# A dense stage's start, its first unit and the places of its side steps, rearranged

## The chip, the cores and the metric

One NeuronCore of a Trainium2 chip. The metric is the device time of one execution in microseconds, median over the runs; lower is better. Engines: PE (TensorE, products into the banks of PSUM; PEld is its weight loads), DVE (VectorE), ACT (ScalarE), POOL (GpSimd), SP (SyncE, which issues the DMAs).

## What is computed

One layer of a decoder trunk on 256 tokens of width 1024, in float32:

```python
h = rmsnorm(x, g_mix)
proj = h @ w_in                                   # 1024 x 7168, split by columns
y_a = diff_attention(da_q, da_k, da_v, lam, ...)  # 4 heads, two maps each, ALiBi
y_b = hgrn2(hg_q, hg_f, hg_i, hg_g, ...)          # gated linear recurrence, 4 heads
mk, mv = split(rmsnorm(mem, g_mem) @ w_mem_kv)
y_c = cross_attention(ca_q, mk, mv)               # 4 heads
gt = sigmoid(gates)
merged = gt[0] * (y_a @ w_branch[0]) + gt[1] * (y_b @ w_branch[1]) + gt[2] * (y_c @ w_branch[2])
x = x + merged @ w_out
x = x + grouped_moe(rmsnorm(x, g_ffn), ...)       # 16 experts in 4 groups, 2 per token
return rmsnorm(x, g_final)
```

## The kernel before

The work has a dense part (everything up to `merged @ w_out`) and the experts behind it. The dense part is a list of 24 jobs (`JOBS`), made of 21 units (`UNITS`) of 512 weight columns each: job 0 is `hg_f`, 1 `hg_q`, 2 `hg_i`, 3 `hg_g`, 4 to 6 `da_q`, `da_k`, `da_v`, 7 `mv`, 8 `mk`, 9 `ca_q`, 10 and 11 the gates of hg, then the other gates, the branches and `w_out`. A job's weights come in four chunks (a branch's half job: two), numbered g through all jobs.

Full accuracy is kept by splitting: ScalarE rounds a chunk of weights to `w_hi` (L637, `split_chunk`), GpSimd (even chunks) or VectorE (odd ones) makes the rest `w_lo` (L432, `split_rest`), and TensorE adds three products, hi by hi, hi by lo and lo by hi (L942 to L944 where the output is turned, L950 to L952 else). `w_hi` and `w_lo` have four buffers each, so the split of chunk g waits until TensorE has used chunk g - 4. The activations `act_hi`, `act_lo` (x, turned by TensorE at L868, L647 and L1363) and `mem_hi`, `mem_lo` are split in the same way.

Job 0 (L929) begins while x and its weights still arrive: its chunks are loaded one by one, and each chunk's three groups of eight products per group of columns follow the turns of x. Ahead of it TensorE runs `WARM` dummy products (L861) and turns `g_mix` (L863).

Beside the jobs stand short steps. `root` turns the tokens' norm factors into a row (L876) that scales job 0's output; `lam` and `lam_in` compute lambda; `mem_t` turns mem; `mem_root` and `mem_row` do for mem what the mean root of x (`mean_root`) and `root` do for x; `hg_p` 0 to 8 are the levels of the gated recurrence (L980 to L982; each multiplies `qp_t` and `ks_t` on VectorE, L1391 to L1393, then says `hg_ready`); `hg_o`, `hg_n`, `hg_y` read, norm and turn its output (L1343 to L1350 are the root in `hg_n` 1, L1477 is `hg_n` 2 and 3, L1002 is `hg_y`); `da_s` are a head's scores and softmax (L1015 on TensorE, L1549 to L1569 on VectorE, L752 on ScalarE), `da_t` turns them (L1024), `da_o` multiplies by the values and copies bank 7 to `o_da` (L1574); `ca_s`, `ca_t`, `ca_o` are the same for the other attention.

`schedule()` writes one order, `ORDER`, of parts, splits, reads and steps, and each of the four engines runs its own share of every entry in that order; semaphores do the rest. After part (n, q) of a job stands the split of the chunk four ahead, and then the steps. Which steps those are comes from `side_work(n - 1)`, a list by job, dealt out over the job's parts in equal shares; the steps of job 0 and the first of job 1 are written into `schedule()`. The mean root of x runs on VectorE ahead of `ORDER`. Weights of later units are loaded into a ring of four slots, as SP finds that both splitting engines are done with a slot; the first loads of the experts wait for the last dense jobs.

Of the kernel before, what the change touches and what calls it, by code (L numbers as in the profile page):

```python
# [31 lines left out]
ALU = mybir.AluOpType  # L32
# [6 lines left out]
P = 128  # L39
# [3 lines left out]
KT = D // P  # L43
HEADS = 4
# [17 lines left out]
FILL = 7  # L62
WARM = 10

# [27 lines left out]
JOBS = []  # L92
# [16 lines left out]

def side_work(job):  # L110

    work = []
    if job == 1:
        work += [("mem_t", 0), ("mem_t", 1)]  # L120
    if job == 2:
        work += [("mem_squares", 0), ("mem_t", 2), ("mem_t", 3), ("mem_root", 0)]
    if job == 4:
        work.append(("mem_row", 0))
    if 2 <= job <= 8:
        work += [("hg_p", level) for level in HG_STEPS[job - 2]]
    if job in (9, 10):
        work.append(("hg_o", job - 9))
    if job == 10:
        work.append(("hg_n", 0))  # L130
    if job == 11:
        work += [("hg_n", 2), ("hg_n", 3)]
    if 8 <= job < 8 + HEADS:
        work.append(("da_o", job - 8))
    if job == 10:
        work.append(("hg_n", 1))
    if 6 <= job < 6 + HEADS:
        work.append(("da_s", job - 6))
    if 7 <= job < 7 + HEADS:
        work.append(("da_t", job - 7))  # L140
    if 13 <= job < 13 + HEADS:
        work.append(("ca_o", job - 13))
    if 12 <= job < 12 + HEADS:
        work.append(("ca_t", job - 12))
    if 11 <= job < 11 + HEADS:
        work.append(("ca_s", job - 11))
    if job == 11:
        work += [("hg_y", 0), ("hg_y", 1)]
    if job == 12:
        work += [("da_n", 0), ("da_n", 1)]  # L150
    if job == 13:
        work += [("da_n", 2), ("da_n", 3)]
    if job == 16:
        work += [("da_y", 0), ("da_y", 1)]
    if JOBS[job] == ("w_ca", 0):
        work.append(("turn_merge", 0))
    if JOBS[job] == ("w_ca", 1):
        work.append(("turn_merge", 1))
    if JOBS[job][0] == "w_out0":
        work += [("x2_t", 0), ("logits", 0)]  # L160
    return work


def schedule():

    order = []  # L170
    chunks = [(n, q) for n in range(NJ) for q in range(PARTS[n])]
    done = 0
    for n in range(NJ):
        beside = side_work(n - 1) if n else []
        share = -(-len(beside) // PARTS[n])

        early = JOBS[n][0] in BRANCH or JOBS[n][0].startswith("w_out")
        for q in range(PARTS[n]):
            order.append(("part", n, q))
            if q == PARTS[n] - 1 and early:  # L180
                order.append(("read", n, 0))
            if done + 4 < len(chunks):
                order.append(("split", *chunks[done + 4]))
            done += 1
            if (n, q) == (0, 1):
                order.append(("side", "gains", 0))
            if (n, q) == (0, 2):
                order.append(("side", "lam_in", 0))
            if (n, q) == (1, 0):
                order += [("side", "lam", 0), ("side", "root", 0), ("read", 0, 0)]  # L190
            order += [("side", *w) for w in beside[q * share:(q + 1) * share]]
        if not early and n > 0:
            order.append(("read", n, 0))
    return order


def build(nc, x_in, mem_in, g_mix, w_in, da_lambda, da_sub_g, lower, out_g, g_mem, w_mem_kv,
          w_branch, w_out, g_ffn, w_router, router_bias, w_gate, w_up, w_down, g_final, out):
    with ExitStack() as ctx:
# [241 lines left out]
        def _(sp):  # L441
# [10 lines left out]

            sp.dma_start(rows_mix[0:KT, :], g_mix.rearrange("l (k p) -> (l k) p", p=P)).then_inc(mix_loaded, 16)
            for t in range(TT):
# [19 lines left out]

            load_first(0)
            for i, (g, n) in enumerate(((g_mem, KT), (g_ffn, KT), (lower, HEADS))):
                sp.dma_start(rows[KT * i:KT * i + n, :], g.rearrange("l (k p) -> (l k) p", p=P))\
                    .then_inc(rows_loaded, 16)
            for q in range(1, 4):
                load_first(q)  # L480
# [127 lines left out]
        @block.scalar  # L608
        def _(act):
            act.wait_ge(warm_ready, 1)  # L610
            act.activation(warm, warm, ACT.Sigmoid)
# [85 lines left out]
            for what, n, k in ORDER:  # L697
# [14 lines left out]
                elif what == "side":  # L712
                    kind = n
# [144 lines left out]
        def _(pe):  # L858
# [5 lines left out]
            for t in range(TT):  # L864
                pe.wait_ge(x_loaded[t], 16)
                for k in range(KT):
                    c = (k % 2) * SEQ + t * P
                    last = pe.transpose(bank[2 + k // 2][:, c:c + P], x[:, t, k * P:(k + 1) * P], ident[:, :])  # L868
                    if t == TT - 1 and k % 2 == 1:
                        last.then_inc(turned_done, 1)  # L870

            def turn_root(root_of, b, n):
# [18 lines left out]
            def job_part(n, q):  # L891
# [32 lines left out]
                if n == 0:  # L924

                    def rows(w, x_, begin=False, end=False):
                        for i in range(2):
                            for m in range(4):
                                last = pe.matmul(first_out[m], w[:, i, m * P:(m + 1) * P], x_[:, 2 * q + i, :],  # L929
                                                 start=(begin and i == 0), stop=(end and i == 1))  # L930
                        return last

                    pe.wait_ge(turned_read, q + 1)
                    rows(hi, x_hi, begin=(q == 0))
                    pe.wait_ge(rest_read, q + 1)
                    rows(hi, x_lo)
                    pe.wait_ge(lo_ready[g % 2], g // 2 + 1)
                    last = rows(lo, x_hi, end=(q == 3))
                elif u in TURNED:
# [370 lines left out]
        def _(dve):  # L1310
# [64 lines left out]
            for b in range(4):  # L1375
                rest_turned(act_hi, act_lo, 2 * b, 2 + b, b + 1, gain_t[0])
                if b % 2 == 1:
                    split_rest(dve, 0, b)
            dve.wait_ge(squares_done, 2)
            mean_root(ss_x, r_x, r_ready)  # L1380
            def pairs(buf, m):
# [13 lines left out]
            def job_work(n):  # L1395
# [30 lines left out]
                else:  # L1426
                    done = ACT_JOBS.index(n) + 1 if n in ACT_JOBS else 0
                    if u in ROW_SCALED:
                        dve.wait_ge(job_done, n + 1)
                        dve.wait_ge(r_row_ready, 2 if u == "mk" else 1)  # L1430
                        row = r_mem_row if u == "mk" else r_row
                        dst = {"hg_f": f_t, "hg_q": qp_t, "da_q": q_da, "da_k": k_da, "mk": mk_t, "ca_q": q_ca}[u]
                        for h in range(HEADS if n == 0 else 0):
                            last = dve.tensor_tensor(dst[:, h, :], first_out[h], row[:, :], ALU.mult)
                        for i in range(2 if n > 0 else 0):
                            last = dve.tensor_tensor(dst[:, 2 * i:2 * i + 2, :],
                                                     b[i][:, :].rearrange("p (h s) -> p h s", h=2),
                                                     row[:, :].unsqueeze(1).to_broadcast([P, 2, SEQ]), ALU.mult)
# [45 lines left out]
            def side(kind, k):  # L1484
                if kind == "lam":
                    dve.wait_ge(lam_exp, 2)
# [346 lines left out]
```

## Time and profile before

| | |
|---|---|
| median of 3 runs | 527.32 us (526.88 to 528.17) |
| the profiled execution, its span | 528.61 us, 526.8 us |
| PE busy | 501.0 us, 95% |
| DVE, ACT, POOL busy | 260.3, 197.8, 125.4 us (49%, 38%, 24%) |
| HBM | 149 MB, mean 283 GB/s |

The span runs from the first to the last instruction of the profiled execution. A busy matmul is drawn with a modelled end, so neighbours overlap. "idle before" is the time that an engine stood still ahead of an instruction, with the instruction that ended the wait.

### The profile page before, as it was taken

The numbers are of one execution on the slowest core, as the hardware profiler recorded it, in microseconds if no ns is written. First come the engines' busy times: TensorE is split into PE (matmuls) and PEld (weight loads), VectorE is DVE, ScalarE is ACT, GpSimd is POOL, SyncE is SP. The second block draws the span as 40 slices with busy tenths as digits, with TensorE's granted clock in tenths as the row PEclk, the third lists the DMA queues.
The fourth block names the chain that finished last, engine by engine and source line by source line (L and its number), as shares of the span: only waits on it lengthen the run. The fifth ranks groups of instructions, "written<-read, shape, count | busy, mean of one in ns | idle before, by whom it ended". The sixth has DMA issues, their size and how long they took to land.

```text
span 526.8 us, 7351 instructions
## 1 busy us (share of the span) xinstructions
PE 501.0 (95%) x2914; PEld 341.3 (65%) x2914; DVE 260.3 (49%) x465; ACT 197.8 (38%) x314; POOL 125.4 (24%) x119
## 2 busy tenths in 40 slices
PE   7999999998999899999999988999999999999991
PEld 6987799877988788888888853353436343634340
DVE  2878775688556957752762641131322132212135
ACT  4656543434444577755443520121012101210113
POOL 6735353332432535433533000000000000000000
PEclk9999999999999999999999999999999999999997
DMA  8997444444034544359475799999999999999962
GB/s 307 374 349 275 160 160 160 160 160 160 17 145 160 180 175 149 140 172 341 185 311 223 310 368 371 422 422 418 419 422 420 418 424 421 418 422 422 418 269 85
DMA packets 38161, 149.27 MB, mean 283 GB/s; under 512 B 3661, under 2 KB 4073, under 8 KB 26473
## 3 DMA queue, kind: packets, MB, share of 16 engines
q1 hardware_dynamic: 38120, 148.74, 72.3%
q8 instruction: 25, 0.41, 0.3%
q14 instruction: 16, 0.12, 0.1%
HBM read 147.68 MB, written 1.05 MB: 282 GB/s over the span
## 4 chain that ended last, share of the span: by engine, by line
PE 78%; DVE 10%; DMA 5%; ACT 4%; issue 2%; POOL 0%; DVEq 0%; ACTq 0%; POOLq 0%
PE bank L1215 18%; PE bank L1226 9%; PE bank L950 9%; PE bank L952 9%; PE bank L951 9%; DMA slot<-in_w_exp_up_dram 5%; PE bank L1198 3%; PE bank L942 3%; PE bank L943 3%; PE bank L944 3%; DVE w_lo L432 2%; PE bank L1100 2%; PE bank L1246 1%; PE bank L980 1%; PE bank L1247 1%
## 5 line engine op out<-in xcount | busy, mean ns | idle before, releaser
L432 POOL TENSOR_TENSOR w_lo<-slot,w_hi 128x512 fp32r<-128x512 f32 x84 | 115.1, 1391 | 155.6 <-ACT w_hi L637 155.6
L637 ACT ACTIVATE w_hi<-slot 128x1024 fp32r<-128x1024 f32 x84 | 88.3, 1058 | 89.7 <-PE bank L952 60.8
L1215 PE MATMUL bank<-slot,picked 128*64 128x512 f32 x432 | 98.3, 593 | 2.3 <-ACT picked L799 1.9
L432 DVE TENSOR_TENSOR w_lo<-slot,w_hi 128x1024 fp32r<-128x1024 f32 x42 | 59.6, 1421 | 28.8 <-ACT w_hi L637 27.7
L950 PE MATMUL bank<-w_hi,act_hi 128*128 128x512 f32 x176 | 71.6, 407 | 1.5 <-DVE w_lo L432 1.5
L1215 PEld LDWEIGHTS bank<-slot,picked 128*64 128x64 f32 x432 | 32.0, 137 | 63.3 <-issue 61.1
L952 PE MATMUL bank<-w_hi,act_lo 128*128 128x512 f32 x176 | 68.8, 391 | 0.0
L951 PE MATMUL bank<-w_lo,act_hi 128*128 128x512 f32 x176 | 68.6, 390 | 0.0
L1226 PE MATMUL bank<-slot,a_t 128*64 128x512 f32 x216 | 53.2, 595 | 0.5 <-ACT a_t L816 0.5
L1725 DVE SCALAR_TENSOR_TENSOR down_lo<-bank,small,down_hi 128x512 fp32r<-128x512 f32 x16 | 12.0, 751 | 61.5 <-ACT down_hi L808 61.5
L950 PEld LDWEIGHTS bank<-w_hi,act_hi 128*128 128x128 f32 x176 | 33.1, 188 | 8.2 <-issue 2.1
L952 PEld LDWEIGHTS bank<-w_hi,act_lo 128*128 128x128 f32 x176 | 33.0, 188 | 7.2
L942 PE MATMUL bank<-act_hi,w_hi 128*128 128x256 f32 x128 | 36.9, 288 | 0.6 <-DVE w_lo L432 0.6
L951 PEld LDWEIGHTS bank<-w_lo,act_hi 128*128 128x128 f32 x176 | 33.2, 188 | 6.2
L943 PE MATMUL bank<-act_lo,w_hi 128*128 128x256 f32 x128 | 36.2, 283 | 0.0
L944 PE MATMUL bank<-act_hi,w_lo 128*128 128x256 f32 x128 | 36.2, 283 | 0.0
L1226 PEld LDWEIGHTS bank<-slot,a_t 128*64 128x64 f32 x216 | 16.4, 137 | 28.1 <-issue 27.0
L808 ACT ACTIVATE down_hi<-bank,small 128x512 fp32r<-128x512 f32 x16 | 11.0, 687 | 51.6 <-PE bank L1226 51.6
L816 ACT ACTIVATE a_t<-bank 128x512 f32<-128x512 f32 x8 | 4.8, 598 | 63.6 <-PE bank L1271 63.6
L1740 DVE TENSOR_TENSOR sig<-bank,sig 128x512 f32<-128x512 f32 x8 | 5.5, 692 | 46.4 <-ACT sig L814 46.4
L1743 DVE TENSOR_TENSOR sig<-bank,sig 128x512 f32<-128x512 f32 x8 | 5.5, 692 | 45.5 <-PE bank L1215 45.5
L942 PEld LDWEIGHTS bank<-act_hi,w_hi 128*128 128x128 f32 x128 | 24.5, 191 | 1.3 <-issue 1.1
(285 smaller groups left out, 824.4 us busy)
## 6 DMA issues: line engine op xcount, KB each, us to landing
slot<-in_w_exp_gate_dram SPq DMA_DIRECT2D x27, 1024.0 KB, 16.9
slot<-in_w_exp_up_dram SPq DMA_DIRECT2D x27, 1024.0 KB, 18.4
slot<-in_w_exp_down_dram SPq DMA_DIRECT2D x27, 1024.0 KB, 16.7
slot<-in_w_in_dram SPq DMA_DIRECT2D x13, 2048.0 KB, 8.3
slot<-in_w_branch_dram SPq DMA_DIRECT2D x3, 2048.0 KB, 7.5
slot<-in_w_mem_kv_dram SPq DMA_DIRECT2D x2, 2048.0 KB, 7.8
slot<-in_w_out_dram SPq DMA_DIRECT2D x2, 2048.0 KB, 7.9
slot_half<-in_w_exp_up_dram SPq DMA_DIRECT2D x4, 1024.0 KB, 17.6
```

The costliest lines, as they stand in the source:

```text
L432: last = eng.tensor_tensor(lo[:, rows, :], src[:, rows, :], hi[:, rows, :], ALU.subtract)
L637: act.activation(w_hi[g % 4][:, :].rearrange(as_, n=width), src, ACT.Copy).then_inc(hi_ready, 1)
L942: pe.matmul(dst, hi[:, k, :], x_hi[:, k, :], start=(k == 0), stop=False)
L943: pe.matmul(dst, hi[:, k, :], x_lo[:, k, :], start=False, stop=False)
L944: last = pe.matmul(dst, lo[:, k, :], x_hi[:, k, :], start=False, stop=(k == KT - 1))
L950: pe.matmul(b[t][:, :], t_hi, hi[:, i, :], start=(k == 0), stop=False)
L951: pe.matmul(b[t][:, :], t_hi, lo[:, i, :], start=False, stop=False)
L952: last = pe.matmul(b[t][:, :], t_lo, hi[:, i, :], start=False, stop=(k == kn - 1))
L1198: last = pe.matmul(dst, part[:, t, k * P:(k + 1) * P], hot_s[:, t, :], start=(t == 0 and part is xn_hi), stop=(t == TT - 1 and part is xn_lo))
L1215: last = pe.matmul(b[e * SLOTS:(e + 1) * SLOTS, :], picked[:, k, s0 + e * SLOTS:s0 + (e + 1) * SLOTS], ws[e][j], start=(k == 0), stop=(k = ...
L1226: last = pe.matmul(bank[2 + c][e * SLOTS:(e + 1) * SLOTS, :], a_t[:, k, e * SLOTS:(e + 1) * SLOTS], ws[e][j][:, c * 512:(c + 1) * 512], st ...
L1725: dve.scalar_tensor_tensor(down_lo[:, cols], bank[2 + c][:, :], w_slot[p % 2], down_hi[:, cols].bitcast(F32), ALU.mult, ALU.subtract)\
```

## The change

- Six dummy products instead of ten ahead of x, and three new ones (`AGAIN`) behind the turns of x.
- The loads of `g_mix` and of the three small gain rows are issued by ScalarE, ahead of its other work, instead of SP; SP issues x first.
- In job 0 the lo by hi products of chunk c follow the hi products of chunk c + 1; chunk 3's stand at the end. `chunk_used` is raised after them.
- `side_work` and its shares go. A table `BESIDE` names the steps behind each part.
- The mean root of x becomes a step (`x_root`) after part (0, 2). `root` also scales job 0's output (formerly in the read of job 0), so that the read of job 0 (`read_f`) can stand a chunk later.

```diff
-WARM = 10
+WARM = 6
+AGAIN = 3
...
-def side_work(job):
...
+def hg(*levels):
+    return [("hg_p", level) for level in levels]
+BESIDE = {
+    (0, 1): [("gains", 0)], (0, 2): [("x_root", 0)],
+    (1, 0): [("lam_in", 0)], (1, 1): [("root", 0), ("lam", 0)], (1, 2): [("read_f", 0)],
+    (2, 0): [("mem_t", 0)], (2, 1): [("mem_t", 1)],
+    (3, 0): [("mem_squares", 0), ("mem_t", 2)], (3, 1): [("mem_t", 3)], (3, 3): hg(0),
+    (4, 1): hg(1), (4, 3): hg(2),
+    (5, 1): [("mem_root", 0)], (5, 2): hg(3),
+    (6, 0): [("mem_row", 0)], (6, 1): hg(4), (6, 3): hg(5),
+    (7, 0): [("da_s", 0)], (7, 1): hg(6),
+    (8, 0): hg(7), (8, 1): [("da_t", 0), ("da_s", 1)], (8, 2): hg(8), (8, 3): [("da_o", 0)],
+    (9, 0): [("hg_o", 0)], (9, 1): [("da_t", 1), ("da_s", 2)], (9, 2): [("hg_o", 1)], (9, 3): [("da_o", 1)],
+    (10, 0): [("hg_n", 0)], (10, 1): [("da_t", 2), ("da_s", 3)], (10, 2): [("hg_n", 1)], (10, 3): [("da_o", 2)],
+    (11, 0): [("hg_n", 2), ("hg_n", 3)], (11, 1): [("da_t", 3)], (11, 2): [("hg_y", 0)],
+    (11, 3): [("da_o", 3), ("hg_y", 1)],
+    (12, 1): [("ca_s", 0)],
+    (13, 0): [("ca_t", 0)], (13, 1): [("ca_s", 1)], (13, 2): [("da_n", 0)], (13, 3): [("da_n", 1)],
+    (14, 0): [("ca_o", 0), ("ca_t", 1)], (14, 1): [("ca_s", 2), ("da_n", 2)], (14, 2): [("da_n", 3)],
+    (15, 0): [("ca_o", 1), ("ca_t", 2)], (15, 1): [("ca_s", 3)],
+    (16, 0): [("ca_o", 2)], (16, 1): [("ca_t", 3)],
+    (17, 0): [("ca_o", 3)], (17, 1): [("da_y", 0)], (17, 2): [("da_y", 1)],
+    (21, 0): [("turn_merge", 0)], (22, 0): [("turn_merge", 1)],
+    (23, 0): [("x2_t", 0)], (23, 1): [("logits", 0)],
+}
...
-        beside = side_work(n - 1) if n else []
-        share = -(-len(beside) // PARTS[n])
...
-            if (n, q) == (0, 1):
-                order.append(("side", "gains", 0))
-            if (n, q) == (0, 2):
-                order.append(("side", "lam_in", 0))
-            if (n, q) == (1, 0):
-                order += [("side", "lam", 0), ("side", "root", 0), ("read", 0, 0)]
-            order += [("side", *w) for w in beside[q * share:(q + 1) * share]]
+            for what, k in BESIDE.get((n, q), []):
+                order.append(("read", 0, 0) if what == "read_f" else ("side", what, k))
...
-            sp.dma_start(rows_mix[0:KT, :], g_mix.rearrange("l (k p) -> (l k) p", p=P)).then_inc(mix_loaded, 16)
...
-            load_first(0)
-            for i, (g, n) in enumerate(((g_mem, KT), (g_ffn, KT), (lower, HEADS))):
-                sp.dma_start(rows[KT * i:KT * i + n, :], g.rearrange("l (k p) -> (l k) p", p=P))\
-                    .then_inc(rows_loaded, 16)
-            for q in range(1, 4):
+            for q in range(4):
...
+            act.dma_start(rows_mix[0:KT, :], g_mix.rearrange("l (k p) -> (l k) p", p=P)).then_inc(mix_loaded, 16)
+            for i, (g, n) in enumerate(((g_mem, KT), (g_ffn, KT), (lower, HEADS))):
+                act.dma_start(rows[KT * i:KT * i + n, :], g.rearrange("l (k p) -> (l k) p", p=P))\
+                    .then_inc(rows_loaded, 16)
...
+            for _ in range(AGAIN):
+                pe.matmul(bank[0][:, 0:P], ident[:, :], ident[:, :], start=True, stop=True)
...
-                    def rows(w, x_, begin=False, end=False):
+                    def rows(w, x_, c, begin=False, end=False):
+                        w = w[c][:, :].rearrange(as_, n=width)
                         for i in range(2):
                             for m in range(4):
-                                last = pe.matmul(first_out[m], w[:, i, m * P:(m + 1) * P], x_[:, 2 * q + i, :],
+                                last = pe.matmul(first_out[m], w[:, i, m * P:(m + 1) * P], x_[:, 2 * c + i, :],
                                                  start=(begin and i == 0), stop=(end and i == 1))
                         return last
 
+                    def rows_lo(c):
+                        pe.wait_ge(lo_ready[c % 2], c // 2 + 1)
+                        return rows(w_lo, x_hi, c, end=(c == 3))
+
                     pe.wait_ge(turned_read, q + 1)
-                    rows(hi, x_hi, begin=(q == 0))
+                    rows(w_hi, x_hi, q, begin=(q == 0))
                     pe.wait_ge(rest_read, q + 1)
-                    rows(hi, x_lo)
-                    pe.wait_ge(lo_ready[g % 2], g // 2 + 1)
-                    last = rows(lo, x_hi, end=(q == 3))
+                    rows(w_hi, x_lo, q)
+                    if q > 0:
+                        rows_lo(q - 1).then_inc(chunk_used, 1)
+                    if q < 3:
+                        return
+                    last = rows_lo(3)
...
-            dve.wait_ge(squares_done, 2)
-            mean_root(ss_x, r_x, r_ready)
...
-                    if u in ROW_SCALED:
+                    if u in ROW_SCALED and n > 0:
...
-                        for h in range(HEADS if n == 0 else 0):
-                            last = dve.tensor_tensor(dst[:, h, :], first_out[h], row[:, :], ALU.mult)
-                        for i in range(2 if n > 0 else 0):
+                        dst = {"hg_q": qp_t, "da_q": q_da, "da_k": k_da, "mk": mk_t, "ca_q": q_ca}[u]
...
+                if kind == "x_root":
+                    dve.wait_ge(squares_done, 2)
+                    mean_root(ss_x, r_x, r_ready)
+                elif kind == "root":
+                    dve.wait_ge(job_done, 1)
+                    dve.wait_ge(r_row_ready, 1)
+                    for h in range(HEADS):
+                        last = dve.tensor_tensor(f_t[:, h, :], first_out[h], r_row[:, :], ALU.mult)
+                    last.then_inc(row_scaled, 1)
```

## Rows read from the trace of the kernel before

**Rows 1.** The page: busy time of each engine, share of the span, instructions.

```profile
PE 501.0 (95%) x2914; PEld 341.3 (65%) x2914; DVE 260.3 (49%) x465; ACT 197.8 (38%) x314; POOL 125.4 (24%) x119
```

**Rows 2.** Waits of PE, 0 to 200 us: instruction, awaited one, total us, times, longest.

```profile
PE bank L980 <- DVEq L1527: 2.7, 2, 1.7
...
PE bank L950 <- DVE w_lo L432: 1.5, 1, 1.5
PE bank L1024 <- DVE o_da L1574: 1.5, 1, 1.5
PE bank L929 <- ACT w_hi L637: 1.3, 1, 1.3
PE bank L982 <- DVE mem_lo L1363: 1.0, 1, 1.0
PE bank L942 <- DVE w_lo L432: 0.6, 1, 0.6
PE bank L929 <- POOL w_lo L432: 0.5, 1, 0.5
```

**Rows 3.** Timeline, 104.5 to 111 us: start, us, engine, line, names, count, idle before.

```profile
107.38 1.79 DVE L1392 TENSOR_TENSOR qp_t<-qp_t,tot 128x512 f32<-128x512 f32 x1
...
108.26 0.39 PE L951 MATMUL bank<-w_lo,mem_hi 128*128 128x512 f32 x1
...
108.49 0.39 PE L952 MATMUL bank<-w_hi,mem_lo 128*128 128x512 f32 x1
...
109.89 1.15 PE L980 MATMUL bank<-qp_t,ks_t 128*64 128x64 f32 x32 [1.01 <-DVEq L1527]
```

**Rows 4.** Timeline, 0 to 13 us.

```profile
0.80 0.41 SPq L453 DMA_DIRECT2D rows_mix<-in_g_mix_dram  x1
...
1.26 0.83 SPq L455 DMA_DIRECT2D x<-in_x_dram  x2
...
1.57 4.64 PE L861 MATMUL bank<-ident 128*128 128x128 f32 x20 [1.57 <-POOL ident L565]
...
6.34 2.60 PE L868 MATMUL bank<-ident,x 128*128 128x128 f32 x16
...
8.39 0.84 ACT L647 ACTIVATE act_hi<-bank,small 128x256 fp32r<-128x256 f32 x2 [1.76 <-PE bank L868]
...
9.11 1.05 ACT L637 ACTIVATE w_hi<-slot 128x1024 fp32r<-128x1024 f32 x1
...
10.22 1.22 PE L929 MATMUL bank<-act_hi,w_hi 128*128 128x256 f32 x8 [1.28 <-ACT w_hi L637]
```

**Rows 5.** DMA issues by line: count, KB each, median us to landing.

```profile
x<-in_x_dram SPq DMA_DIRECT2D x2, 512.0 KB, 4.0
```

**Rows 6.** Groups of DVE, 163 to 187 us: shapes, count, busy us, mean ns, idle before.

```profile
L432 DVE TENSOR_TENSOR w_lo<-slot,w_hi 128x1024 fp32r<-128x1024 f32 x4 | 4.9, 1220 | 0.1
L1477 DVE SCALAR_TENSOR_TENSOR o_hg<-o_hg,small,g_hg 128x128 f32<-128x128 f32 x8 | 4.2, 601 | 0.0
...
L1556 DVE TENSOR_REDUCE small<-p_da 128x1 f32<-128x128 f32 (+1 forms) x4 | 1.1, 345 | 0.0
L1549 DVE SCALAR_TENSOR_TENSOR p_da<-distance,bank 128x384 f32<-128x384 f32 x2 | 1.0, 551 | 2.9 <-PE bank L1024 2.9
...
L1569 DVE SCALAR_TENSOR_TENSOR p_da<-p_da,small 128x128 f32<-128x128 f32 (+1 forms) x2 | 0.8, 419 | 0.0
...
L1574 DVE COPY o_da<-bank 128x256 f32<-128x256 f32 x1 | 0.4, 418 | 0.0
...
L1560 DVE RECIPROCAL small<-small 128x4 f32<-128x4 f32 x1 | 0.2, 177 | 1.9 <-ACT p_da L752 1.9
```

**Rows 7.** Timeline of DVE, 174 to 188 us: the twelve steps of a root: first, fourth, last.

```profile
175.41 0.91 DVE L1343 TENSOR_SCALAR small<-small 128x8 f32<-128x8 f32 x1
...
178.85 0.17 DVE L1348 TENSOR_TENSOR small<-small 128x8 f32<-128x8 f32 x1
...
180.47 0.17 DVE L1350 SCALAR_TENSOR_TENSOR small<-small 128x8 f32<-128x8 f32 x1
```

More of the change, by code:

```diff
@@ L107 @@
 HG_STEPS = [[0], [1], [2], [3], [4, 5], [6, 7], [8]]
-def side_work(job):
[L118 to L161, printed above, removed]
@@ L1431, in job_work @@
                         row = r_mem_row if u == "mk" else r_row
-                        dst = {"hg_f": f_t, "hg_q": qp_t, "da_q": q_da, "da_k": k_da, "mk": mk_t, "ca_q": q_ca}[u]
-                        for h in range(HEADS if n == 0 else 0):
-                            last = dve.tensor_tensor(dst[:, h, :], first_out[h], row[:, :], ALU.mult)
-                        for i in range(2 if n > 0 else 0):
+                        dst = {"hg_q": qp_t, "da_q": q_da, "da_k": k_da, "mk": mk_t, "ca_q": q_ca}[u]
+                        for i in range(2):
                             last = dve.tensor_tensor(dst[:, 2 * i:2 * i + 2, :],
@@ L1484, in side @@
             def side(kind, k):
-                if kind == "lam":
+                if kind == "x_root":
[7 more added lines that the diff above has]
+                    last.then_inc(row_scaled, 1)
+                elif kind == "lam":
                     dve.wait_ge(lam_exp, 2)
```

## Prediction

> **What bounds the kernel now.** I began with the busy time of each engine: TensorE 95% of the span, no other engine above half [rows 1]. A share that high says that the span is the sum of TensorE's products and of the moments when it stands still, so the next view is the list of what TensorE waited for, over the first 200 us [rows 2]. Seven entries stand there. Before its first product proper it waits 1.3 us for `w_hi` (L637), then once 0.5 us for the first `w_lo` of GpSimd. After that it is stopped six times by VectorE: 0.6 and 1.5 us for a `w_lo`, 1.0 us for the last `mem_lo`, twice for the note that a gate level is ready (2.7 us together), 1.5 us for the copy of `o_da` out of bank 7. Every one of these lies in jobs 0 to 11, and in each the thing awaited is a short step queued on VectorE behind longer ones. VectorE is not full; it is asked at the wrong moments.
>
> These figures are a little short of what a stop costs. In the stretch before one of them, two products of 512 columns begin 0.23 us apart, while each is drawn 0.39 us long [rows 3]. The idle time is counted from the drawn end, so each stop loses 0.39 - 0.23 = 0.16 us more than the wait says: 109.89 - 108.49 - 0.23 = 1.17 us where the view says 1.01. The GpSimd stop and the six VectorE ones are 7.8 us in the view, and 7.8 + 7 x 0.16 = 8.9 us in truth.
>
> What follows job 11 is shifted, not shortened: from job 13 on the order is the same, the loads of the experts' weights are released by the dense jobs' own ends, and TensorE goes from the last job to the experts without another queue in between. I therefore take a microsecond saved in the first 190 us as a microsecond off the span. If the experts' loads were bound by transfers that do not depend on those jobs, this step would fail; I know of none.
>
> **The change part by part.**
>
> *Start.* Ten dummy products are 20 instructions, 4.64 us from 1.57 us; then come the turn of `g_mix` and, at 6.34 us, the turns of x [rows 4]. x was issued at 1.26 us, behind `rows_mix` (0.80 us, on SP 0.41 us long); a half of x is on its way 4.0 us at the median [rows 4, 5]. In the trace x is thus there by about 5.3 us, and it is the dummies that TensorE finishes first. Six dummies take 12/20 x 4.64 = 2.8 us and end at 4.4 us. x issued 0.46 us earlier arrives at about 4.8 us. The turns begin 1.5 us earlier (6.34 - 4.8). From there to the first product the chain is turn, `act_hi` at 8.39, `w_hi` at 9.11, product at 10.22 [rows 4]: three links on two engines that all move with the turns, if the first chunk of weights is there. Bounds: nothing, if that chunk sets the time after all, and 1.8 us if x is there at the dummies' end. I take 1.5. The four small loads now issued by ScalarE (0.41 us each by the nearest row) stand ahead of its table load, on an engine that is first needed when `g_mix` is turned, at 4.4 us: 0.8 + 4 x 0.41 = 2.4 us and a table load later it is still free, so they cost nothing, and under 1 us were that cover gone. The three dummies behind the turns are 6 instructions, 1.4 us at the spacing of the first ones; between turns (6.34 + 2.60 = 8.94) and first product (10.22) there are 1.28 us free, so they cost 0 to 0.1 us.
>
> *A chunk's rest one chunk later.* In job 0 the product with `w_lo` of a chunk now stands behind the next chunk's first 16 products, which is over 1.5 us of cover for the 0.5 us wait on GpSimd: that stop goes. In exchange `w_hi` of a chunk is released one chunk later, and ScalarE's split of chunk 4 and up is queued on that. ScalarE has the turns and the squares of x to do in that time, so I take nothing; the other bound is one stop of the kind that was removed, 0.8 us.
>
> *Steps placed one by one.* No instruction is added or taken away here, only the place in the four queues. `x_root` and `lam_in` move behind the split of a chunk (stop of 0.6 gone), `root`, `lam` and the read of job 0 follow one or two chunks later (1.5 gone), `hg_p` 0 goes from two chunks into job 3 to its end, behind all of `mem_t` (1.0 gone), and the levels of `hg_p` get two chunks between them where they had one (2.7 gone). What is queued behind: `x_root` waits for ScalarE's squares and holds VectorE's split of chunk 7; TensorE's turn of the root, now after the second chunk of job 1, waits for it. It needs that at the earliest two chunks after job 0, so I see no new stop; if the small steps are held, up to 1 us. ScalarE's read of job 0 holds the splits behind it in turn; they are for chunks at least four ahead.
>
> *One place where a stop comes back.* Chunk 1 of job 10 now has `da_t` 2 and `da_s` 3, chunk 2 `hg_n` 1, chunk 3 the copy `da_o` 2, job 11 begins with `hg_n` 2 and 3, and TensorE wants first `da_t` 3 (needs that copy) and then, a chunk later, `hg_y` 0 (needs `hg_n` 3). All of it is one line on VectorE. From the end of chunk 1 of job 10: `w_hi` 1.05 [rows 4], `w_lo` 1.2, scores 1.0 and maxima 1.1 with a small step 0.2, ScalarE's exponentials 1.9 (the wait in front of L1560), the rest of the softmax 2.0 (0.2 + 0.8 and two scalings taken as large), `w_lo` 1.2, the copy 0.4, and `hg_n` 2 and 3 4.2: 14.2 us [rows 6]. Between them stands the root of `hg_n` 1, twelve small steps: 2.4 us at 0.2 us a step, while in the trace the first three took 178.85 - 175.41 = 3.4 us beside GpSimd and all twelve 5.2 us [rows 7]. So 16.6 to 19.4 us. TensorE meanwhile has five chunks of 12 products, 5 x 12 x 0.23 = 13.8 us, and 20 small products at about 0.1 us, 2.0 us: 15.8 us. It will stand still there for 0.8 to 3.6 us. I take 2.8, since GpSimd works in that stretch as it did in the trace. The present stop of 1.5 us at this place is inside the 8.9 that I strike out, so it is not saved but replaced.
>
> *Sum.* 1.5 + 8.9 - 2.8 = 7.6 us. The profiled execution took 528.61 us, 1.8 us more than its span; 528.6 - 7.6 = 521.0 for it. That execution is 1.3 us above the median of the runs shown, so for the median: 527.3 - 7.6 = **519.7 us**.
>
> *A rule against the start.* The dummies, products of 128 columns, take 4.64 / 20 = 0.23 us each, the turns of x right behind them, 128 columns as well, 2.60 / 16 = 0.16 [rows 4], and later on 512 columns take 0.23 [rows 3]. I read this as TensorE's lower level of 1.2 GHz at the start and the step to 2.4 GHz during the turns. The Trainium skill, page "TensorE: Matmul & The Clock Gate", section "What's actually happening", says that the throttled state is the default and that activity releases it. By that rule fewer dummies, with a gap before x, can put the release off; by the rows alone the release would come when it came. The sum by the rule is in the third rival.
>
> **The rivals.**
>
> *Nothing new stands in the way* (the root of `hg_n` 1 is not held, and the copy is in time). For it: most of the steps of `hg_n` 1 take 0.2 us each [rows 7]. Against it: the line on VectorE is longer than TensorE's work even at its lower bound. 527.3 - 1.5 - 8.9 = 516.9 us.
>
> *More stops stay.* Three pairs of gate levels (1 to 2, 4 to 5, 6 to 7) have two chunks (5.5 us) and one level's products (1.15 us [rows 3]) between them, 6.7 us. VectorE needs in that time a chunk's `w_hi` and `w_lo` (1.05 and 1.2) and a mask and three multiplications at some 0.65 us (an estimate, half of L432's 1.2, which has twice the columns [rows 6]), 4.9 us. But one multiplication that was held took 1.79 us [rows 3], 1.1 us more. With three of the four held at each pair, VectorE needs 8.2 us and TensorE stops for 1.5 us three times, 4.5 us in all; for two of the pairs it is 3.0 us. With the three: 527.3 - 7.6 + 4.5 = 524.2; with two 522.7. I put this rival at 523.3 us. For it: both stops of this kind in the trace have a held multiplication in front. Against it: a pair now has 2.8 us more than there.
>
> *A late clock, in a mild form.* The release comes after as much slow work as before, 4 dummies' worth (1.8 us) into job 0; products there take twice as long for that time, which loses 0.9 us: 520.6 us. This is the page's rule.
>
> *Slower: the clock stays low through the first unit and into the second.* The mechanism is the same, the place is from 8.7 us on. A product of 256 columns, now half of the 0.23 us of one twice as wide [rows 3], would need 0.11 us more. The gain of 7.6 us is used up after 7.6 / 0.11 = 69 of job 0's 96 products. Through job 0 and half of job 1, 144 products, it loses 15.8 us: 535.5 us. For it speaks only that the start is thinned out. Against it: the three dummies behind the turns, and the present kernel, which keeps its pace through stops of over 1 us [rows 2].
>
> *It does not do what it says*: the start is set by the first chunk of weights and the moved steps only trade places, within 1.6 us of now.
>
> **How the numbers follow.** Forecast 0.50, nothing new 0.13, more stops 0.20, mild clock 0.08, no effect 0.04, long slow clock 0.05. The likeliest is 519.7 us. The range goes from a little under the second case, 516.4, to a little over the third, 523.9; it leaves out the tails of both and the last two cases, together about 0.2. About 0.3%, 1.6 us, is what a measurement of this kernel can tell from no change: faster by more 0.91, within it 0.04, slower 0.05.
>
> **What would show it.** In TensorE's list of waits of the new kernel: no entry for L929 on GpSimd, none on `mem_lo`, none on the note of a gate level; a new or larger wait of `da_t` 3 (L1024) and of `hg_y` 0 (L1002) on VectorE. The first product at about 8.7 us. The first chunk of job 13's products about 8 us earlier. If the gate levels still stop TensorE, the second rival holds; if products of job 0 stand 0.2 us apart, the clock. The prediction is wrong if the experts begin as much earlier as forecast and the end does not follow, or if VectorE's line in jobs 10 and 11 is longer than its steps added up.

## The result, and the profile after

The changed kernel takes **526.27 us** at the median (524.98 to 526.94, 11 runs), the kernel before 527.18 beside it (526.51 to 528.62): a ratio of 0.9971, 95% interval 0.9959 to 0.9984. That is 0.9 us less, where 7.6 were forecast. Between the two profiled executions the span fell from 526.8 to 524.5 us. TensorE's first product of the experts begins at 306.01 us in place of 308.47, so 2.5 us of gain reach the experts and 2.3 the end. The profiled execution of before was 1.4 us above its median (528.61), that of the changed kernel (526.27) on it; hence 2.3 us in the profiles and 0.9 in the medians.

The page of the changed kernel: the busy times, answering [rows 1], and the granted clock in 40 slices of 13 us, where before has a 9 in each slice but the last.

```profile
PE 500.9 (95%) x2912; PEld 341.6 (65%) x2912; DVE 260.7 (50%) x465; ACT 198.9 (38%) x314; POOL 123.6 (24%) x119
...
PEclk9999999999998999999999999999999999999997
```

The busy time is what it was. The 8 in the thirteenth slice is new. TensorE's waits from 0 to 200 us, answering [rows 2]:

```profile
PE bank L1002 <- DVE o_da L1557: 4.5, 1, 4.5
PE bank L829 <- POOL ident L529: 1.6, 1, 1.6
PE bank L900 <- ACT w_hi L605: 1.3, 1, 1.3
PE bank L920 <- POOL w_lo L401: 1.0, 1, 1.0
```

The stop on GpSimd in job 0 is gone, and so are both waits on `w_lo` of VectorE, `mem_lo` and both gate levels. L829 are the dummies, as before. Two stops are to be looked at: 4.5 us at `da_t` 3 (L1002), where 1.5 stood, and a new one of 1.0 at the first product of job 1 (L920). `hg_y` 0 doesn't wait.

The timeline of the changed kernel, 0 to 23 us and one line of the gate levels, answering [rows 3, 4]: start, us, engine, line, operation, names, shapes, count, idle time before.

```profile
0.80 0.86 SPq L423 DMA_DIRECT2D x<-in_x_dram  x2
...
1.57 2.93 PE L829 MATMUL bank<-ident 128*128 128x128 f32 x12 [1.57 <-POOL ident L529]
...
4.63 2.35 PE L836 MATMUL bank<-ident,x 128*128 128x128 f32 x16
...
6.43 0.84 ACT L615 ACTIVATE act_hi<-bank,small 128x256 fp32r<-128x256 f32 x2 [1.51 <-PE bank L836]
...
7.80 1.06 ACT L605 ACTIVATE w_hi<-slot 128x1024 fp32r<-128x1024 f32 x1 [0.53 <-DMA slot<-in_w_in_dram]
...
8.90 1.22 PE L900 MATMUL bank<-act_hi,w_hi 128*128 128x256 f32 x8 [1.25 <-ACT w_hi L605]
...
17.21 2.01 ACT L605 ACTIVATE w_hi<-slot 128x1024 fp32r<-128x1024 f32 x2 [0.97 <-DMA slot<-in_w_in_dram]
...
18.35 6.00 POOL L401 TENSOR_TENSOR w_lo<-slot,w_hi 128x512 fp32r<-128x512 f32 x4 [1.83 <-ACT w_hi L605]
...
22.01 0.36 PE L920 MATMUL bank<-act_hi,w_hi 128*128 128x256 f32 x1 [0.98 <-POOL w_lo L401]
...
106.50 1.15 PE L958 MATMUL bank<-qp_t,ks_t 128*64 128x64 f32 x32
```

The turns begin 1.7 us earlier than before and the first product 1.3 (10.22 to 8.90): in front of `w_hi` ScalarE now waits 0.53 us for the first chunk of weights. The median time of a half of x (4.0 in [rows 5]) is 4.1 us here. Then ScalarE waits again, 0.97 us, for unit 1, which lands at 17.21; GpSimd rounds the rest of its first chunk, and TensorE waits for that. Job 1 begins at 22.01 in place of 22.95, so 0.94 us of the start's 1.3 and of job 0's stop of 0.7 are left. The gate level at 106.50 follows without idle time.

The same view from 149 to 174 us, answering [rows 6, 7]:

```profile
149.50 2.26 DVE L1439 TENSOR_TENSOR tmp<-o_hg 128x1024 f32<-128x1024 f32 x1
151.79 1.22 DVE L1440 TENSOR_REDUCE small<-tmp 128x8 f32<-128x1024 f32 x1
153.04 1.23 DVE L401 TENSOR_TENSOR w_lo<-slot,w_hi 128x1024 fp32r<-128x1024 f32 x1
...
159.49 2.60 POOL L401 TENSOR_TENSOR w_lo<-slot,w_hi 128x512 fp32r<-128x512 f32 x2 [6.59 <-ACT w_hi L605]
159.56 2.81 DVE L1552 SCALAR_TENSOR_TENSOR p_da<-p_da,small 128x128 f32<-128x128 f32 x2
...
163.97 2.48 POOL L401 TENSOR_TENSOR w_lo<-slot,w_hi 128x512 fp32r<-128x512 f32 x2 [1.88 <-ACT w_hi L605]
164.10 1.15 DVE L1326 TENSOR_TENSOR small<-small 128x8 f32<-128x8 f32 x1
165.29 1.19 DVE L1327 SCALAR_TENSOR_TENSOR small<-small 128x8 f32<-128x8 f32 x1
...
167.85 0.42 DVE L1557 COPY o_da<-bank 128x256 f32<-128x256 f32 x1
168.19 2.18 DVE L1451 SCALAR_TENSOR_TENSOR o_hg<-o_hg,small,g_hg 128x128 f32<-128x128 f32 x8
...
168.42 0.88 PE L1002 MATMUL bank<-ident,p_da 128*128 128x128 f32 x3 [4.53 <-DVE o_da L1557]
...
173.54 0.60 PE L980 MATMUL bank<-ident,o_hg 128*128 128x128 f32 x4
```

From 149.5 to 171.5 us VectorE is at work all the time but for the exponentials. Beside GpSimd's two roundings the last softmax step takes 2.81 us (0.8 in [rows 6]) and two steps of the root 1.15 and 1.19 (0.17 where GpSimd rests). The copy that `da_t` 3 needs is done at 168.27. Busy time, count, granted clock (the number behind POOL), DMA share and GB/s by stretch:

```profile
core 0: us, PE busy (x) PEld busy (x) DVE busy (x) ACT busy (x) POOL busy (x), PEclk, DMA share, GB/s
...
165.00:170.00 5.00, 1.58 (x6) 1.42 (x7) 4.90 (x12) 0.53 (x2) 1.45 (x2) 0.59 0.12 25
170.00:175.00 5.00, 5.00 (x20) 4.03 (x19) 1.50 (x3) 1.20 (x2) 0.07 (x1) 0.73 0.96 392
```

In the middle of the stop the granted clock falls to 0.5, the 1.2 GHz level (read us by us it is 1.00 from 164 to 165 us, 0.94 in the next and 0.50 from 166 on), and stays there until some 173 us; the twelve products of chunk (11, 2) are run mostly at that level. The Trainium skill, page "TensorE: Matmul & The Clock Gate", section "HAM oscillation — how this bites in real kernels", tells of a kernel whose TensorE went back to the throttled state in its waits for data; this stretch agrees, with VectorE as the one waited for.

**Where the gain went**, in the two profiles: start 1.3, GpSimd's stop 0.7, five stops of VectorE 5.8 + 5 x 0.16 = 6.6, the old stop at `da_t` 3 1.7; against it the stop ahead of job 1 1.1, the new one at `da_t` 3 4.7, and the clock 2.0 (worked out below): 10.3 - 7.8 = 2.5 us, which is what arrives at the experts.

### The profile page after: what moved, and what is told of

The parts are those of the page before. It is cut to its first block, busy times and chain, and to the rows that moved or that the text cites. A ratio compares the mean times of both kernels' runs of the same rounds, so it can differ in the third digit from the quotient of the medians.

```text
span 524.5 us, 7348 instructions
## 1 busy us (share of the span) xinstructions
PE 500.9 (95%) x2912; PEld 341.6 (65%) x2912; DVE 260.7 (50%) x465; ACT 198.9 (38%) x314; POOL 123.6 (24%) x119
## 3 DMA queue, kind: packets, MB, share of 16 engines
HBM read 147.68 MB, written 1.05 MB: 284 GB/s over the span
## 4 chain that ended last, share of the span: by engine, by line
PE 80%; DMA 8%; DVE 6%; ACT 2%; issue 1%; SPq 1%; POOL 1%; DVEq 0%; ACTq 0%
PE bank L1193 17%; PE bank L928 10%; PE bank L930 10%; PE bank L929 9%; PE bank L1204 9%; DMA slot<-in_w_exp_up_dram 5%; PE bank L920 4%; PE bank L921 3%; PE bank L922 3%; PE bank L1176 3%; DMA slot<-in_w_in_dram 2%; PE bank L1078 2%; PE bank L958 1%; PE bank L1224 1%; PE bank L1225 1%
## 5 line engine op out<-in xcount | busy, mean ns | idle before, releaser
L401 POOL TENSOR_TENSOR w_lo<-slot,w_hi 128x512 fp32r<-128x512 f32 x84 | 113.3, 1370 | 154.9 <-ACT w_hi L605 154.9
L401 DVE TENSOR_TENSOR w_lo<-slot,w_hi 128x1024 fp32r<-128x1024 f32 x42 | 55.9, 1332 | 37.8 <-ACT w_hi L605 37.1
L920 PE MATMUL bank<-act_hi,w_hi 128*128 128x256 f32 x128 | 37.1, 290 | 1.0 <-POOL w_lo L401 1.0
L920 PEld LDWEIGHTS bank<-act_hi,w_hi 128*128 128x128 f32 x128 | 24.5, 191 | 1.7 <-issue 1.5
```

What stands on the lines that cost most here:

```text
L401: last = eng.tensor_tensor(lo[:, rows, :], src[:, rows, :], hi[:, rows, :], ALU.subtract)
L920: pe.matmul(dst, hi[:, k, :], x_hi[:, k, :], start=(k == 0), stop=False)
```

## The experiments

Two theories. **A**: VectorE's line in jobs 10 and 11 stops TensorE at `da_t` 3, the stop lets the clock fall, and without both the end comes 6 to 7 us earlier. **B**: the end is held by something behind the jobs, so that a stop less gives nothing. Each kernel was timed against the kernel before on one chip; the ratio is to that, and 0.9971 is the changed kernel's own.

**The copy ahead of the root.** Places of the steps in jobs 10 to 12, shortened to the entries that change:

```diff
-(10, 2): [("hg_n", 1)], (10, 3): [("da_o", 2)],
-(11, 0): [("hg_n", 2), ("hg_n", 3)], (11, 1): [("da_t", 3)], (11, 2): [("hg_y", 0)], (11, 3): [("da_o", 3), ("hg_y", 1)],
-(12, 1): [("ca_s", 0)],
+(10, 3): [("da_o", 2)],
+(11, 0): [("hg_n", 1)], (11, 1): [("da_t", 3)], (11, 2): [("hg_n", 2), ("hg_n", 3)], (11, 3): [("da_o", 3)],
+(12, 1): [("ca_s", 0)], (12, 2): [("hg_y", 0), ("hg_y", 1)],
```

> The changed kernel with one group of steps placed otherwise: the copy of ("da_o", 2) is issued on VectorE ahead of ("hg_n", 1), which moves from behind chunk (10, 2) to behind (11, 0); ("hg_n", 2) and 3 move behind (11, 2), both turns of hg_y behind (12, 2). In the changed kernel's profile TensorE stands still 4.7 us ahead of da_t 3 and the granted clock is 0.5 for some 7 us from the middle of that stop, which costs another 2.0 us in chunk (11, 2). Theory A (VectorE's line in jobs 10 and 11 makes the stop, the stop makes the clock fall, and the end follows TensorE): the stop is at most 0.5 us, no fall of the clock there, 526.3 - 6.2 = 520.1 us, between 519.5 and 521.5. Rival B (something behind the jobs, as the experts' weight stream, sets the end): the stop goes and the time stays within 1 us of 526.3. Rival C (the clock falls at that place whatever TensorE did before): 522 to 523 us, with the clock at 0.5 near 166 to 173 us still.

Measured: **519.78 us** (519.28 to 520.24), ratio 0.9856 (0.984 to 0.9873). Its timeline at that place and its stretch of 165 to 170 us:

```profile
163.82 0.52 PE L1002 MATMUL bank<-ident,p_da 128*128 128x128 f32 x3
```

```profile
165.00:170.00 5.00, 5.00 (x26) 4.15 (x25) 4.66 (x12) 1.39 (x3) 3.02 (x3) 1.00 0.94 364
```

No stop, the clock at full. Its first product of the experts is at 299.48 us, 6.5 us ahead of the changed kernel's, and its span (517.9) is shorter by 6.6: the end follows. B falls, and so does the rival of a clock that falls anyway. The same edit puts `hg_n` 1 to 3 and `hg_y` two to four parts later, so the 6.5 us belong to all these places together.

**The stop filled.** The wait stays, TensorE works during it:

```diff
 def da_t(h):
+    if h == HEADS - 1:
+        pe.wait_ge(hgo_read, 2)
+        fill(10)
     pe.wait_ge(das_ready, h + 1)
     if h >= 1:
         pe.wait_ge(dao_read, h)
```

`fill(10)` runs ten products into bank 4, which is free once `hg_o` has been read (`hgo_read`).

> The changed kernel, but ahead of the wait of da_t 3 TensorE runs ten products of 128x256 whose output nobody reads (about 4.3 us at full clock), so that it is at work during most of the 4.7 us stop; the wait itself ends when it did. Theory A (the stop lets the clock fall): no 0.5 clock behind 165 us, chunk (11, 2) at 0.23 us a product, 2.0 us less than the changed kernel: about 524.3 us. Rival C (the clock falls for another reason): chunk (11, 2) at 0.40 us a product as before, 526 to 527 us.

Measured: 524.42 us (523.85 to 525.38), ratio 0.9944 (0.9931 to 0.9958). Its timeline and stretches:

```profile
163.92 4.48 PE L1081 MATMUL bank<-masks,ident 128*128 128x256 f32 x20
168.63 0.52 PE L1005 MATMUL bank<-ident,p_da 128*128 128x128 f32 x3 [0.23 <-DVE o_da L1560]
171.75 0.60 PE L980 MATMUL bank<-ident,o_hg 128*128 128x128 f32 x4
```

```profile
165.00:170.00 5.00, 4.77 (x24) 3.89 (x23) 4.90 (x12) 0.73 (x2) 1.66 (x2) 1.00 0.14 13
170.00:175.00 5.00, 5.00 (x26) 4.09 (x25) 2.40 (x5) 1.55 (x2) 1.85 (x2) 1.00 1.00 389
```

`da_t` 3 comes no earlier (168.63), but from it to `hg_y` 0 pass 171.75 - 168.63 = 3.12 us where the changed kernel needs 173.54 - 168.42 = 5.12. The idle time let the clock fall, and that costs 2.0 us beside the stop itself; the medians differ by 1.9 us, the ratios by 1.4. It is not one profile's accident: the mean granted clock is 0.984 to 0.990 in all eleven executions of the changed kernel, 0.991 to 0.993 in the six here, 0.992 to 0.994 in the four of the kernel ahead.

**The copy's wait alone taken away.** Head 3 turns and multiplies in bank 5, which nothing else holds at that time:

```diff
-if h >= 1:
+if 1 <= h < HEADS - 1:
     pe.wait_ge(dao_read, h)
+own = bank[5 if h == HEADS - 1 else 7]
...
-        pe.wait_ge(das_read, HEADS)
+        pe.wait_ge(dao_read, HEADS)
```

The last pair stands in `ca_s` 0, which uses bank 5 next; the other places where head 3 names its bank are left out.

> The changed kernel, but the turn and product of attention head 3 (da_t 3, da_o 3) use bank 5, which was read long before, in place of bank 7: da_t 3 then waits for no copy of ("da_o", 2), and no step of VectorE is moved. Theory A (it is VectorE's line that is late, not the copy alone): the stop moves to hg_y 0, which waits for hg_n 2 and 3 until about 170.4 us in the changed kernel's trace, while TensorE would come to it at about 166.8: a stop of 3.6 us there, so only some 1.1 us less if the clock falls there too (about 525.2), 3.1 less if it doesn't (523.2). Rival D (the copy's wait alone holds TensorE, and the rest of VectorE's line is early enough): no stop, 519.6 us.

Measured: 527.64 us (526.40 to 528.35), ratio 1.0002 (0.9991 to 1.0013). Its timeline:

```profile
168.02 2.53 POOL L401 TENSOR_TENSOR w_lo<-slot,w_hi 128x512 fp32r<-128x512 f32 x2 [1.69 <-ACT w_hi L605]
168.07 4.20 DVE L1453 SCALAR_TENSOR_TENSOR o_hg<-o_hg,small,g_hg 128x128 f32<-128x128 f32 x8
...
172.33 1.12 PE L980 MATMUL bank<-ident,o_hg 128*128 128x128 f32 x4 [5.54 <-DVE o_hg L1453]
```

The stop moved to `hg_y` 0, as theory A has it, but it is 5.5 us and not 3.6, and the time is 2.4 us above the higher of the two expected: TensorE's earlier chunk called GpSimd's next rounding into `hg_n` 2 and 3, which took 4.20 us in place of 2.18. The whole line on VectorE is late, not the copy alone.

**GpSimd kept out of the root.**

```diff
 if what == "split" and chunk_no(n, q) % 2 == 0:
+    if (n, q) == (12, 0):
+        pool.wait_ge(dao_read, 3)
     split_rest(pool, n, q)
```

> The changed kernel, but GpSimd waits for the copy of ("da_o", 2) ahead of rounding the rest of chunk (12, 0), which lay at 164.0 to 166.5 us, beside hg_n 1. Theory F (VectorE's small steps are held while GpSimd works): the two steps of hg_n 1 that took 1.15 and 1.19 us take 0.17, the copy ends 2.0 us earlier, the stop ahead of da_t 3 is 2.6 us in place of 4.7; hg_n 2 and 3 then lie beside GpSimd and take 4.2 us in place of 2.2, so hg_y 0 waits some 0.8 us; a stop of 2.6 us lets the clock be (before had one of 2.7 us at full clock): 526.3 - 2.1 + 0.8 - 2.0 = 523.0 us; 525.0 if the clock falls at the shorter stop as well. Rival H (the two steps are long for another reason): they stay at over 1 us, the copy isn't earlier, 526 us.

Measured: 523.76 us (523.39 to 523.86), ratio 0.9928 (0.9913 to 0.9943). Its timeline:

```profile
164.44 0.17 DVE L1328 TENSOR_TENSOR small<-small 128x8 f32<-128x8 f32 x1
164.64 0.17 DVE L1329 SCALAR_TENSOR_TENSOR small<-small 128x8 f32<-128x8 f32 x1
...
166.18 0.42 DVE L1559 COPY o_da<-bank 128x256 f32<-128x256 f32 x1
166.52 4.23 DVE L1453 SCALAR_TENSOR_TENSOR o_hg<-o_hg,small,g_hg 128x128 f32<-128x128 f32 x8
...
166.68 2.60 POOL L401 TENSOR_TENSOR w_lo<-slot,w_hi 128x512 fp32r<-128x512 f32 x2 [4.26 <-DVE o_da L1559]
...
166.75 0.87 PE L1004 MATMUL bank<-ident,p_da 128*128 128x128 f32 x3 [2.52 <-DVE o_da L1559]
...
171.45 0.60 PE L982 MATMUL bank<-ident,o_hg 128*128 128x128 f32 x4
```

```profile
165.00:170.00 5.00, 3.25 (x10) 2.70 (x11) 4.97 (x9) 0.86 (x2) 2.60 (x2) 0.67 0.50 160
```

The two held steps are 0.17 us, and the hold now lies on `hg_n` 2 and 3: GpSimd's work is what holds VectorE. The stop is 2.5 us, and the clock fell all the same (0.67 from 165 to 170 us; over five of the six executions the mean clock is 0.987 to 0.990, over one 0.992): from `da_t` 3 to `hg_y` 0 it is 4.70 us, 1.6 more than at full clock. The time lies between the 523.0 us expected with the clock kept and the 525.0 with it lost. That a stop of 2.6 us would leave the clock alone was argued from one of 2.7 us in the kernel before, and that was misread: 2.7 in [rows 2] is the sum of two waits, the longer of 1.7. The expected wait at `hg_y` 0 didn't come, as the slower TensorE reached it later. The Trainium skill, page "SBUF — State Buffer", section "Who interferes with whom", says that a VectorE instruction with two inputs in SBUF contends with a GpSimd one that reads SBUF, and that the later one is blocked until the other ends. The two root steps, the softmax step and `hg_n` 2 and 3 are of that kind, and the rows agree. Not only that kind is held in the traces: the first three steps of the root in [rows 7] have one input and take 0.91 to 1.22 us beside GpSimd.

**The old places.** Jobs 10 to 12 as in the kernel before, all else as changed (the lines taken out are left out):

```diff
+(10, 2): [("da_s", 3)], (10, 3): [("da_t", 2)],
+(11, 0): [("hg_n", 0)], (11, 1): [("da_o", 2), ("hg_n", 1)], (11, 2): [("da_t", 3)],
+(12, 0): [("hg_n", 2), ("hg_n", 3)], (12, 1): [("da_o", 3), ("ca_s", 0)], (12, 2): [("hg_y", 0), ("hg_y", 1)],
```

> The changed kernel with the steps of jobs 10 to 12 placed as in the kernel before (da_s 3 behind (10, 2), da_t 2 behind (10, 3), hg_n 0 in job 11, da_o 2 and hg_n 1 behind (11, 1), da_t 3 behind (11, 2), hg_n 2 and 3 and hg_y in job 12), all else as changed. Theory A (the new places of these jobs alone cost 4.7 us of stop and 2.0 us of clock): the old places had stops of 1.7 and 2.7 us there at full clock, so 526.3 - 6.7 + 1.7 to 4.4 = 521.3 to 524.0 us, with the clock at full. Rival (the new places of these jobs gain over the old ones all the same): over 526.3.

Measured: 523.61 us (522.75 to 526.03), ratio 0.9933 (0.9911 to 0.9956). In its list of waits, and in its stretches:

```profile
PE bank L1001 <- DVE o_da L1556: 2.7, 1, 2.7
```

```profile
165.00:170.00 5.00, 2.58 (x12) 1.79 (x10) 4.44 (x5) 4.26 (x6) 2.54 (x2) 1.00 0.64 214
```

The new places of these three jobs cost 2.0 us (by the ratios) to 2.7 (by the medians) against the old ones. That the time lies in the expected 521.3 to 524.0 us is in part luck: in the kernel before the stop at `da_t` 3 was 1.7 us (1.5 in the view), and the 2.7 of [rows 2] is the sum of two waits at gate levels, which lie elsewhere. With 1.7 alone the sum gives 521.3. Here a stop of 2.7 us at `da_t` 3 passed at full clock; but the six executions fall in two groups, 522.75 to 523.14 us with a mean clock of 0.992 to 0.993, and 524.07 to 526.03 with 0.986 to 0.990.

**The start undone; the rest multiplied at once; both.** First the old dummies (10 and none) and the small loads back on SP; then the first unit in the old order; then both, with the copy ahead of the root.

```diff
-WARM = 6
-AGAIN = 3
+WARM = 10
+AGAIN = 0
...
```

```diff
-if q > 0:
-    rows_lo(q - 1).then_inc(chunk_used, 1)
-if q < 3:
-    return
-last = rows_lo(3)
+last = rows_lo(q)
```

> The changed kernel with the start as before: 10 warm products and none behind the turns of x, and the rows of the gains loaded from SP in the order of before. The prediction's step (the start is worth its 1.5 us to the end): 1.3 to 1.5 us more than the changed kernel, 527.6 to 527.8. Theory E (job 1 can't start before unit 1's load is on the chip, at 17.2 us in both traces, and its chunk 4 is rounded by GpSimd): the first product comes 1.3 us later, the stop of 1.16 us ahead of job 1 goes, 0 to 0.4 us more: 526.3 to 526.7.

> The changed kernel with the first unit as before: the rest of a chunk of job 0 is multiplied right behind the chunk, not a chunk later. The prediction's step: the stop on GpSimd's w_lo in job 0 comes back, 0.5 us in the view and 0.7 by the pitch, and all behind it is later by that: 527.0 us. Rival G (job 1 can't start before GpSimd has rounded the rest of its first chunk, which is at 21.8 to 22.0 us whatever job 0 does): the stop ahead of job 1, 1.0 us in the view, shrinks by what job 0 loses, and the time stays at 526.3, within 0.3 us.

> The steps' places alone, with the copy ahead of ("hg_n", 1) as in e1_copy_first; the start and job 0 are those of before. Against e1_copy_first (519.8 us) the start costs about 0.5 us, as e3_start_undone did, and job 0's stop 0 to 0.7 us: 520.3 to 521.0. If the start and job 0 are worth the 1.5 + 0.7 us that the prediction gave them, 522.0.

Measured: 526.82 us, ratio 0.9995 (0.9985 to 1.0005); 526.75 us, 0.9987 (0.9975 to 0.9999); 520.30 us, 0.9861 (0.9842 to 0.9881). The first two lie between what each side expected, and their times don't decide: against the changed kernel both are 0.5 us longer by the medians, but 1.3 and 0.8 by the ratios. Their timelines say more; first the start undone, then the rest at once:

```profile
9.55 1.21 PE L901 MATMUL bank<-act_hi,w_hi 128*128 128x256 f32 x8 [1.73 <-ACT w_hi L606]
...
17.92 2.01 ACT L606 ACTIVATE w_hi<-slot 128x1024 fp32r<-128x1024 f32 x2 [1.02 <-DMA slot<-in_w_in_dram]
...
22.71 0.36 PE L921 MATMUL bank<-act_hi,w_hi 128*128 128x256 f32 x1 [1.03 <-POOL w_lo L401]
```

```profile
11.69 1.22 PE L900 MATMUL bank<-act_hi,w_lo 128*128 128x256 f32 x8 [0.51 <-POOL w_lo L401]
...
17.48 2.01 ACT L605 ACTIVATE w_hi<-slot 128x1024 fp32r<-128x1024 f32 x2 [1.13 <-DMA slot<-in_w_in_dram]
...
22.28 0.36 PE L916 MATMUL bank<-act_hi,w_hi 128*128 128x256 f32 x1 [0.39 <-POOL w_lo L401]
```

From the landing of unit 1 (where ScalarE's wait ends) to job 1's first product it is 22.71 - 17.92 = 4.79 us, 22.28 - 17.48 = 4.80, 22.01 - 17.21 = 4.80 in the changed kernel, and 22.74 - 17.93 = 4.81 with both undone. What job 0 does ahead of that is hidden: its GpSimd stop comes back (0.51) and the one ahead of job 1 shrinks by about as much (0.98 to 0.39). So the rest a chunk later gives next to nothing. The start gives what it moves unit 1's landing, 0.7 us in this pair of profiles; over all profiles unit 1 lands at 16.95 to 17.61 us with the new start (eight kernels) and at 17.92 and 17.93 with the old one. The theory on record had the landing fixed at 17.2 us; that was wrong, it shifts with the loads ahead of it. With both undone the places alone make 520.30 us, 7.3 us under the kernel before by the ratio; with the new start and first unit as well it was 7.6. Nearly all of the gain is the order of the steps.

**Job 1's first rests swapped**, on top of the copy ahead of the root: VectorE rounds that of chunk (1, 0), GpSimd that of (1, 1). GpSimd's side; VectorE's is its mirror, and on both a wait keeps the order in which `lo_ready` counts:

```diff
-if what == "split" and chunk_no(n, q) % 2 == 0:
+if what == "split" and (chunk_no(n, q) % 2 == 0) != (chunk_no(n, q) in (4, 5)):
+    if chunk_no(n, q) in (5, 6):
+        pool.wait_ge(lo_ready[chunk_no(n, q) % 2], chunk_no(n, q) // 2)
     split_rest(pool, n, q)
```

> e1_copy_first (519.8 us), and the rests of job 1's first two chunks change engines: VectorE rounds that of (1, 0), GpSimd that of (1, 1). In e1_copy_first's trace ScalarE is done with chunk (1, 0) at 18.1 us, GpSimd works on its rest from 18.17 until about 21 us, VectorE does nothing until 19.07, and TensorE stands 0.98 us ahead of job 1 until 21.83. Theory J (that stop is GpSimd's slowness alone, and the end follows): VectorE is done with it at about 19.5, the stop goes, GpSimd has the rest of (1, 1) by some 22 us, 2 us before it is wanted: 518.8 us. Rival (something else of job 1, as the root that VectorE works on from 20.5 us, takes its place, or the end doesn't follow): 519.5 to 520 us.

Measured: **518.70 us** (518.44 to 520.53), ratio 0.9843 (0.9823 to 0.9862). Its timeline:

```profile
18.11 1.29 DVE L401 TENSOR_TENSOR w_lo<-slot,w_hi 128x512 fp32r<-128x512 f32 x2 [0.78 <-ACT w_hi L607]
```

VectorE needs 1.29 us for it, and TensorE's wait ahead of job 1 is gone from the list. The median is 1.1 us lower, as expected, though the two intervals overlap; the span (516.6 against 517.9) says the same. This is the fastest version, 8.8 us under the kernel before by the medians and 8.3 by the ratio.

## Why the prediction was wrong

By its number the last rival came, "within 1.6 us of now", at a chance of 0.04, and by half of its mechanism: the first chunk of weights does end the wait ahead of the first product, and most of the time won up to there was lost again at `da_t` 3. But the start did come 1.3 us earlier, and the stops that were to go went. The other rivals did not come: the gate levels have no wait, and job 0's products stand 0.12 us apart (eight from 9.96 to 10.92 us), so the clock was not late there. What held: the start as far as the first product (1.3 us, 1.5 forecast), the stops that go (all of them did), the place of the stop that comes back, and that a microsecond saved in the first 190 us is one off the end.

**The step that failed is "One place where a stop comes back".** It gave that place 2.8 us, with 3.6 as the upper end; it measured 4.7, and 2.0 of clock on top. Up to the copy the forecast's own terms are 14.2 - 4.2 = 10.0 us without the root, with it 12.4 to 15.2 from the end of chunk (10, 1). That end was at 150.71 us and the copy was done at 168.27: 17.6. Three terms make the difference from 12.4. The root took 4.4 us, 2.0 more; that is what the 2.8 allowed for (0.8 and 2.0), so it is no part of the miss. VectorE was not free at 150.71: `hg_n` 0 ran until 153.01 and `w_lo` began at 153.04, 2.3 us after the chunk in place of 1.05. And the last part of the softmax took 3.9 us in place of 2.0, as its last step was held by GpSimd as well. 12.4 + 2.0 + 1.3 + 1.9 = 17.6. The forecast allowed for GpSimd in the root and in `hg_n` 2 and 3 only, and began its line with an idle VectorE. It also asked for the stop over the whole line, to `hg_y` 0; TensorE came to `da_t` 3, an earlier point of it, after 13.0 us (163.73), and 17.6 - 13.0 = 4.6 is the stop to within 0.1 us. Behind it `hg_n` 2 and 3, priced at 4.2 us, took 2.2, and `hg_y` 0 had nothing more to wait for. A line on VectorE longer than its steps added up is a sign of being wrong that the forecast itself had named.

**The clock was argued away.** Against the clock's rivals, which it looked for at the start alone, the forecast set that the kernel keeps its pace through stops of over 1 us. That was true of those stops, and says nothing of one of 4.7. Counted with the stop it is the largest part of the miss: 1.9 + 2.0 us.

**"I take nothing" for the first unit was wrong by 1.1 us.** The forecast followed the release of `w_hi` to ScalarE and saw time to spare. What ended last was the landing of unit 1 and then GpSimd's rounding. 1.9 + 2.0 + 1.1 and 0.2 of the start are 5.2 of the forecast 7.6 us; 2.4 are left, against 2.5 measured at the experts. These are the profiles. The medians moved by 0.9 us only, as the profiled execution of the kernel before, from which the stops were read, is 1.4 us above its median; where the other executions are shorter no trace shows. With the stop and the job 1 wait repaired the same change gives 518.70 us. That is below the forecast's 519.7, which has a new stop in it, and 1.8 above its 516.9 for a change with none.

## What to carry to other kernels

Where steps are placed by hand, write out the line of each engine up to every point at which the bound engine asks for something, begin it with what the engine still has on hand, and where a trace shows a kind of step held beside another engine, charge that time to every step of the kind that can lie there. Price a stop of several microseconds of TensorE as its length and the products behind it at half clock, and give it up first: here putting one short copy ahead of twelve small steps, and the steps behind them later, was worth 6.5 us. A wait removed at the start is worth only what it moves the next load or rounding that ends later.

## What was not expected of the hardware

By the idle time in the view, a stop of 4.5 us cost 2.0 us more by the clock, one of 2.5 us 1.6 more, one of 5.5 us 1.35 (with bank 5, the two groups of turns of `hg_y` begin 5.23 us apart; with the stop filled, at full clock, 3.88). One of 2.7 us in the old places cost nothing in the profile and, by the mean clock, something in half of the executions. So its length alone doesn't say whether the clock falls, and these runs don't show what does. And a VectorE step of 0.17 us can take 1.2 beside GpSimd, eight steps of 2.18 us together 4.2: what a step costs depends on the moment at which it is issued, and moving a wait of TensorE moves GpSimd's work onto other steps.
